# HGRN mixer: a chunk's masking of its level products moves in front of the next chunk's differences in the program order of VectorE

**Profiler page.** One profiled execution on the slowest core, in us unless ns is written; L12 is line 12 of the kernel. 1 busy time (PEld: TensorE's weight loads), 2 busy tenths in 40 slices (PEclk: granted clock), 3 DMA queues, 4 the chain that ended last, 5 costly groups with the idle time before them and its releaser, 6 DMA issues. The chain is left out here.

```text
span 1658.7 us, 31346 instructions
## 1 busy us (share of the span) xinstructions
PE 1418.9 (86%) x12439; PEld 1243.1 (75%) x12439; DVE 871.4 (53%) x2622; ACT 526.7 (32%) x1099; POOL 397.6 (24%) x404
## 2 busy tenths in 40 slices
PE   3666899979896898897999979997989899789877
PEld 2555698768685887886777869886878898779746
DVE  5975736363593626445736541636556534643444
ACT  4334423134323432212423343223532433321011
POOL 4221232432001342223210124243200333221001
PEclk7879898979897999886899989897999999879878
DMA  7122122322134334064322323243214414338101
GB/s 189 65 74 68 52 79 89 121 80 94 41 106 128 92 91 92 28 58 152 109 63 74 120 86 104 64 132 94 87 40 137 109 54 129 128 67 196 56 9 54
DMA packets 166792, 149.82 MB, mean 90 GB/s; under 512 B 63440, under 2 KB 155352, under 8 KB 164856
## 3 DMA queue, kind: packets, MB, share of 16 engines
q1 hardware_dynamic: 95928, 76.38, 16.9%
q10 hardware_dynamic: 70720, 71.44, 14.6%
HBM read 124.42 MB, written 23.37 MB: 89 GB/s over the span
## 5 line engine op out<-in xcount | busy, mean ns | idle before, releaser
L1033 POOL TENSOR_TENSOR wlo<-wraw,whi 128x512 fp32r<-128x512 f32 (+1 forms) x224 | 298.3, 1363 | 478.0 <-ACT whi L1080 477.9
L2214 PE MATMUL psum<-whi,hhi 128*128 128x256 f32 (+1 forms) x896 | 283.0, 316 | 37.3 <-DVE r L1497 16.4
L2214 PE MATMUL psum<-wlo,hhi 128*128 128x256 f32 (+1 forms) x896 | 272.5, 304 | 0.0
L2214 PE MATMUL psum<-whi,hlo 128*128 128x256 f32 (+1 forms) x896 | 272.3, 304 | 0.0
L2209 PE MATMUL psum<-hhi,whi 128*128 128x288 f32 (+2 forms) x672 | 230.0, 342 | 2.9 <-DVE hlo L1541 1.6
L2214 PEld LDWEIGHTS psum<-whi,hhi 128*128 128x128 f32 x896 | 191.8, 214 | 47.3 <-issue 44.3
L2209 PE MATMUL psum<-hhi,wlo 128*128 128x288 f32 (+2 forms) x672 | 218.9, 326 | 0.0
L2209 PE MATMUL psum<-hlo,whi 128*128 128x288 f32 (+2 forms) x672 | 218.7, 325 | 0.0
L2214 PEld LDWEIGHTS psum<-wlo,hhi 128*128 128x128 f32 x896 | 191.6, 214 | 0.7 <-issue 0.5
L2214 PEld LDWEIGHTS psum<-whi,hlo 128*128 128x128 f32 x896 | 190.7, 213 | 0.0
L2541 PE MATMUL psum<-wraw,mixT 128*128 128x256 f32 x768 | 177.2, 390 | 3.0 <-DVE xo L2139 3.0
(11 more groups left out here) (335 smaller groups left out, 2358.8 us busy)
## 6 DMA issues: line engine op xcount, KB each, us to landing
wraw<-in_w_in ACTq DMA_DIRECT2D x50, 1024.0 KB, 5.3
wraw<-in_w_out ACTq DMA_DIRECT2D x14, 1024.0 KB, 5.3
x<-xo SPq DMA_DIRECT2D x48, 128.0 KB, 2.3
r<-x SPq DMA_DIRECT2D x12, 512.0 KB, 4.3
r<-in_c_rot SPq DMA_DIRECT2D x4, 1088.0 KB, 7.0
wraw<-in_w_in ACTq DMA_DIRECT2D x4, 1056.0 KB, 5.7
r<-in_x_prompt SPq DMA_DIRECT2D x8, 512.0 KB, 4.8
r<-WTm SPq DMA_DIRECT2D x4, 1024.0 KB, 12.4
```

Of the source, the lines that this page charges most:

```text
L1033: nc.gpsimd.tensor_tensor(wlo[:, hslot[b], ks, 0:width], wraw[:, wslot[b], ks, 0:width], whi[:, hslot[b], ks, 0:width].bitcast(F32), ALU.s ...
L2214: mm = nc.tensor.matmul(bank.t[:, 0:width], x[:, kt, c], w[:, sl, kt, 0:width], start=first, stop=last)
```

**Starting point.**

| | before |
|---|---|
| median of three runs | 1662.32 us |
| profiled execution | 1660.3 us, span 1658.7 us |
| TensorE (PE) busy | 1418.9 us, 86% |
| VectorE (DVE) busy | 871.4 us, 53% |
| ScalarE (ACT) busy | 526.7 us, 32% |
| GpSimd (POOL) busy | 397.6 us, 24% |
| granted TensorE clock, mean | 0.894 |

**Task.**

```python
def step(s, inp):                       # one chunk
    qc, kc, vc, gc = inp
    cum = jnp.cumsum(gc, axis=2)
    inter = jnp.einsum('bhtk,bhkv->bhtv', qc * jnp.exp(cum), s)
    rel = cum[:, :, :, None, :] - cum[:, :, None, :, :]
    decay = jnp.exp(jnp.where(causal[:, :, None], rel, -jnp.inf))
    ...
    scores = jnp.einsum('bhtk,bhtsk,bhsk->bhts', qc, decay, kc)
    o = inter + jnp.einsum('bhts,bhsv->bhtv', scores, vc)
    last = cum[:, :, -1:, :]
    s = jnp.exp(last[:, :, 0, :])[..., None] * s + jnp.einsum('bhsk,bhsv->bhkv', kc * jnp.exp(last - cum), vc)
    return s, o
```

**Change tried.** Two lines of the plan change places. It has an effect on VectorE alone: A0 has no part on another engine, and on ScalarE the order stays P, AX, Q. It concerns every chunk that has a successor in its mix, 14 of the 18.

```diff
                 out += [((br, n, c), "B0")]
+                out += [((br, n, c), "P")]
                 out += [((br, n, c + 1), "A0")] * more
-                out += [((br, n, c), "P")]
                 out += [((br, n, c + 1), "AX")] * more
                 out += [((br, n, c), "Q")]
```

**Effect.** Change in run time: +1.0%.

The changed kernel takes 1676.86 us (median of six runs, 1672.44 to 1691.38) against 1662.2 us for the kernel before on the same chip. The ratio is 1.010, with a 95% interval of 1.0056 to 1.0143. On another chip, beside the last experiment, it came out as 1.0108 (1.0072 to 1.0143). The change makes the kernel slower by about 1%, nearly three times the 0.35% that was forecast; the median lies at the upper end of the range given.

A forecast was written before the change was run, and what follows sets the result against it. TensorE was taken as busiest, the mix's chain counting only where filler runs out. 8.9 us at C, 1 to 2 us from a few other chunks, less 1.5 us and some lag given back, left about 6 us: 1668 us, range 1660 to 1678.

The forecast's parts named there:

- the path to the output matmuls: HGRN mixes: differences, AX, Q and C come 1.77 us later; waits at C grow by 8.9 us in all.
- five places: Cases where TensorE's filler runs out at C, 11.6 us in all before; each wait grows by 1.77 us.
- the other nine swapped chunks: Remaining swapped HGRN chunks: mostly in slack, a few of them may add 1 to 2 us.
- the earlier release of the scores bank: S5 set-up: P frees the bank 3.02 us sooner; about half counted, 1.5 us gained.
- TensorE gives some of the lag back: Where TensorE is the limit again, some of the lag is given back; no separate size stated.

The follow-up runs named there:

- the last experiment: The changed kernel with 7, 10, 4 and 3 idle matmuls in front of each mix's first C: 1673.15 us, ratio 1.0072 to the kernel before.

**Why the prediction was wrong in size and right in direction.**

The main cause of the loss is the queue on ScalarE, through which most of the 11 us come by which TensorE's idle time over the whole span grew (239.8 us before, 250.9 and 250.8 in two traces of the changed kernel). Masking in front of the differences starts the differences 1.66 us later (in the first chunk of the second mix the masking begins at 456.06 us and the differences at 457.72); the exponentials of the next chunk start later by as much, and the copies of this chunk's masked products, which stand behind the exponentials in ScalarE's order, come later although their input is ready earlier. The chunk's output matmuls wait for these copies. Shown by one more swap, on ScalarE alone: with the copies in front of the exponentials the changed kernel took 1648.93 us where the kernel before took 1659.82 on the same chip, TensorE's 18.6 us of waits for the copies were gone, and its idle time over the span was 235.7 us. That swap does more than undo the lag, and it was not tried on the kernel before, so the run shows the path and not the price of each part. That ScalarE keeps its order here is in the trace: it sat idle for 2.7 us with the copies' input ready. The Trainium skill, "TensorE: Matmul & The Clock Gate", section "Architectural detail: the array is 16× 32×32, not 1× 128×128", calls the queues of ScalarE and VectorE strict first-in, first-out; for ScalarE the trace agrees, with those 2.7 us.

Point by point:

- That the path to the output matmuls pays, and mostly in five places: right for most of it. The waits there grew from 11.6 to 18.6 us. The forecast was 1.77 us in each of five, 8.9 us; four grew by 1.42 to 1.81 us, the fifth by 0.34.
- That the other nine swapped chunks lie mostly in slack: roughly right. Four of the five places are the first chunks of the mixes. With the swap in these alone the kernel lost 9.2 us, 2.3 us for each of 4 swaps; with the swap in the later chunks alone 6.6 us, 0.7 us for each of 10.
- That the earlier release of the scores bank is worth half of its 3 us: wrong, and of the other sign. The S5 set-up's first matmuls did wait 3.1 us less, and its second group waited 4.7 us longer, for copies behind the late exponentials. A further 2.7 us, in the preparation of the mLSTM mixer, was not counted at all. Of these, 1.65 us lie in the first mix (8.28 us before, 9.93 now), and the trace shows the same queue there: the matmuls wait for VectorE, which waits for an activation that stands behind the late exponentials and the copies on ScalarE. The other 1.1 us, in the fourth mix, were not followed. The output matmuls' 7.0 us, the S5 set-up's 1.4 and these 2.7 come to the 11.1 us by which TensorE's idle time grew; the forecast's terms came to some 8.4 to 9.4 before the part given back.
- That TensorE gives some of the lag back, 2.4 to 3.4 us by the forecast's sum: this is the step that failed. The forecast took the duration of a matmul as given. Over the whole span the same matmuls took 3.1 us longer in one trace of the changed kernel (1422.0 against 1418.9 us) and 8.6 us longer in another (1427.5), so a loss stood where a gain was counted. It arises in the four HGRN mixes, where they were busy 400.6 us instead of 390.0 at a lower granted clock, 10.6 us more, nearly as much as the waits; in the rest they were 7.5 us shorter in the first trace and 1.7 us in the second, and why is not shown. Behind a wait of 5.03 us the output matmuls of the second mix's first chunk ran at half clock and took 0.63 to 0.66 us a pair; behind 3.22 us they had taken 0.39 to 0.41, and the clock fell later (0.93, then 0.58).
- That the clock's part hangs on TensorE's idling was tested: with idle matmuls that filled most of the first waits, the output matmuls of the second mix ran at the full clock (0.39 to 0.43 us, granted clock 1.00), and the useful matmuls of the four mixes took 394.1 us instead of 400.3. The time was 1673.15 us against 1678.37 without them, with intervals of the ratios to the kernel before that overlap (1.0047 to 1.0097, and 1.0072 to 1.0143). Over the whole span the useful matmuls took 1424.6 us with the idle work, between the 1422.0 and 1427.5 us of the two traces without it. So the clock's part is shown inside the mixes, while its worth in the whole time stays open. The mean granted clock of the runs points the same way without settling it: 0.892 over six runs of the changed kernel, 0.896 over the 15 of the kernel before beside them (the two executions profiled first had 0.895 and 0.894).

The Trainium skill, "TensorE: Matmul & The Clock Gate", section "What's actually happening", says that the throttled clock is TensorE's default state and that activity releases it. The traces agree: 0.50 behind a wait of 5.03 us, and 1.00 where idle matmuls took its place. A forecast by that rule would have added to each longer wait a stretch at half rate. Here that was about 1.5 us behind the first wait of the second mix: the lag stood at 5.83 us when the output matmuls began and at 7.33 us at the next level products.

**What to carry to other kernels.**

Before an operation is moved on one engine, look at what it releases on the next engine and at what stands in front of that in the next engine's queue: an input that is ready 3 us earlier is worth nothing behind an instruction that waits for something later. Here the same move cost 1% with one order of ScalarE, and with another nothing was lost. A lag is only a loss where TensorE's filler has run out; there the wait is to be priced together with the slower matmuls that may follow it.

**What the runs showed of the hardware that was not expected.**

The granted clock can fall some time after a wait. In the third mix of the changed kernel the matmuls right behind a wait of 2.17 us ran for 2.3 us at a granted clock of 1.00, and the next stretch of 2.1 us had 0.53, with TensorE busy throughout:

```profile
910.60:912.90 2.30, 2.28 (x24) 2.17 (x24) 2.30 (x9) 0.00 (x0) 0.00 (x0) 1.00 0.74 257
912.90:915.00 2.10, 2.10 (x9) 1.74 (x6) 2.02 (x11) 0.00 (x0) 0.00 (x0) 0.53 0.37 123
```

In the kernel before, where this wait was 0.45 us, the clock stayed at 1.00 over the same matmuls and the filler behind them:

```profile
900.30:903.00 2.70, 2.70 (x20) 2.35 (x17) 2.66 (x9) 0.00 (x0) 0.00 (x0) 1.00 0.29 97
```

The clock also makes the waits vary: in the kernel with the swap in the later chunks alone, the first wait of the second mix was 4.52 us, though its order there is that of before (3.22 us): the same 32 filler matmuls in front of it took 7.63 us there and 8.96 us before. Runs of one kernel spread, 1668.83 to 1691.38 us over all runs of the changed one, so that differences of a few microseconds are not settled by their medians; how much of the spread is the clock is not shown.
